# Sample state steps: both query groups ahead of both outer-product groups, and one bank wait per product

**Profiler page.** One profiled execution on the slowest core, in us unless ns is written; L12 is line 12 of the kernel. 1 busy time (PEld: TensorE's weight loads), 2 busy tenths in 40 slices (PEclk: granted clock), 3 DMA queues, 4 the chain that ended last, 5 costly groups with the idle time before them and its releaser, 6 DMA issues.

```text
span 1608.6 us, 24729 instructions
## 1 busy us (share of the span) xinstructions
PE 1566.0 (97%) x9910; PEld 1078.0 (67%) x9910; DVE 870.1 (54%) x1808; ACT 274.4 (17%) x566; POOL 58.4 (4%) x105
## 2 busy tenths in 40 slices
PE   6999999999999999999999999999999999999997
PEld 3899887765798544444459999877659965444443
DVE  2676764565652444334558777656476434334436
ACT  3110000112200431111131100011120033111111
POOL 0000000001001100000000000000010001000000
PEclk9999999999999999999999999999999998999999
DMA  9734675488943799999983355535896338999993
GB/s 398 309 122 158 230 285 222 168 351 335 408 150 118 305 397 421 422 420 421 424 339 139 129 190 229 210 140 228 323 418 225 145 131 327 412 421 421 421 421 140
DMA packets 49842, 461.41 MB, mean 287 GB/s; under 512 B 6000, under 2 KB 6256, under 8 KB 10176
## 3 DMA queue, kind: packets, MB, share of 16 engines
q1 hardware_dynamic: 44656, 414.38, 64.6%
q10 hardware_dynamic: 3456, 37.75, 5.6%
q0 software_dynamic: 1616, 7.69, 1.2%
HBM read 415.88 MB, written 43.91 MB: 286 GB/s over the span
## 4 chain that ended last, share of the span: by engine, by line
PE 84%; issue 6%; DMA 5%; DVE 2%; ACT 1%; POOL 1%; DVEq 0%; SPq 0%; ACTq 0%; POOLq 0%
PE ps L797 84%; DMA ring<-stream 2%; DMA state_sample_out<-ring 2%; ACT work L1252 1%; DMA ovd<-sorted_rows 0%; DVEq L1514 0%; DVE rope L1570 0%; POOL sorted_rows L763 0%; DMA cst<-consts 0%; DMA sorted_rows<-work,packed_rows 0%; DVE hT L2120 0%; DVE hT L1588 0%; ACT L1252 0%; POOL kzm L741 0%; POOL rstd L709 0%
## 5 line engine op out<-in xcount | busy, mean ns | idle before, releaser
L797 PE MATMUL ps<-ring,work 128*64 128x512 f32 x1536 | 339.7, 597 | 3.0 <-ACT work L1252 2.6
L797 PEld LDWEIGHTS ps<-ring,work 128*64 128x64 f32 x1536 | 112.4, 137 | 213.1 <-issue 211.5
L797 PE MATMUL ps<-work,ring 128*128 128x160 f32 (+2 forms) x1600 | 231.4, 308 | 0.0
L1252 ACT ACTIVATE work<-ps 128x256 f32<-128x256 f32 (+5 forms) x238 | 101.8, 442 | 737.6 <-PE ps L797 737.1
L797 PEld LDWEIGHTS ps<-work,ring 128*128 128x128 f32 x1600 | 217.5, 191 | 13.4
L797 PE MATMUL ps<-ring,hT 128*32 128x128 f32 (+2 forms) x1776 | 171.4, 313 | 4.0 <-ACT hT L1252 4.0
L797 PE MATMUL ps<-hT,ring 128*128 128x160 f32 (+2 forms) x1024 | 169.9, 321 | 2.7 <-DMA ring<-stream 2.7
L797 PEld LDWEIGHTS ps<-hT,ring 128*128 128x128 f32 x1024 | 149.3, 191 | 20.0 <-DMA ring<-stream 4.4
L797 PE MATMUL ps<-work 128*128 128x288 f32 (+3 forms) x608 | 152.2, 393 | 3.4 <-DVE hT L2094 2.6
L797 PEld LDWEIGHTS ps<-ring,hT 128*32 128x32 f32 (+1 forms) x1776 | 126.8, 132 | 41.9 <-issue 28.6
L797 PEld LDWEIGHTS ps<-work 128*128 128x128 f32 (+1 forms) x608 | 100.7, 186 | 53.9 <-issue 26.9
(11 more groups left out here) (220 smaller groups left out, 1167.6 us busy)
## 6 DMA issues: line engine op xcount, KB each, us to landing
ring<-stream SPq DMA_DIRECT2D x194, 1024.0 KB, 10.6
ring<-stream SPq DMA_DIRECT2D x95, 2048.0 KB, 8.9
state_sample_out<-ring ACTq DMA_DIRECT2D x16, 2048.0 KB, 9.1
state_out<-prm ACTq DMA_DIRECT2D x8, 512.0 KB, 4.2
work<-sorted_rows SPq DMA_DIRECT2D x6, 512.0 KB, 5.0
prm<-params SPq DMA_DIRECT2D x1, 2608.5 KB, 27.5
prm<-params POOLq DMA_DIRECT2D x1, 2608.5 KB, 15.5
cst<-consts SPq DMA_DIRECT2D x1, 1651.0 KB, 20.9
```

The source lines that it names most:

```text
L797: return nc.tensor.matmul(out, lhsT, rhs, start=start, stop=stop, **k)
L1252: return act.activation(out, in_, func, **k)
```

**Old kernel.**

- median of 3 runs: 1609.17 us (1607.76 to 1609.87)
- profiled execution, its own time: 1610.22 us
- its span, first to last instruction: 1608.6 us
- mean granted clock of TensorE: 0.993
- TensorE busy: 1566.0 us, 97%
- VectorE busy: 870.1 us, 54%
- ScalarE busy: 274.4 us, 17%
- state steps: 8 in each layer, first at 301.2 us, last at 1186.8 us

**Task.**

```
xi = exp(log_g[:, None] * (idx + 1.0))
zeta = exp(log_g[:, None] * (chunk - 1.0 - idx))
cross = einsum("bhtd,bhde->bhte", qi, r) * xi
r_new = r * chunk_decay + einsum("bhsd,bhse->bhde", ki * zeta, vi)
```

**Change tried.** Before, a state step was: query products of half 0, outer products of half 0, query products of half 1, outer products of half 1. After it, both halves of query products come first, then the wait for `kzm`, then both halves of outer products. And where each half of outer products first waited for all its four banks and then issued its four products, each product now waits for its own bank just ahead of it.

```
                         def outer(dt):
                             for h in range(HEADS):
-                                wait_free(pe, (l, step, f"{dt}{h}"))
-                            for h in range(HEADS):
                                 key = (l, step, f"{dt}{h}")
+                                wait_free(pe, key)
                                 made(mm(ps[bank(key)][:, :], kzm[32 * h:32 * h + 32, i % 2, dt * P:dt * P + P],
                                         vrs[32 * h:32 * h + 32, :], True, True), key)
...
                             for h in range(HEADS):
                                 last = mm(out[32 * h:32 * h + 32, :], qm[:, i, 2 * h + dt, :], state[:, h, dt, :],
                                           False, i == NB - 1 and dt == 1, skip_group_check=True)
-                            if i == NB - 1 and dt == 1:
-                                made(last, (l, "ysample"))
-                            if dt == 0:
-                                pe.wait_ge(kzm_ready, l * NB + i + 1)
-                            outer(dt)
+                        if i == NB - 1:
+                            made(last, (l, "ysample"))
+                        pe.wait_ge(kzm_ready, l * NB + i + 1)
+                        outer(0)
+                        outer(1)
```

**After the run.** Change in run time: +0.39%.

| | before | changed |
|---|---|---|
| median of 5 runs | 1609.17 us (1607.76 to 1611.25) | 1616.63 us (1613.66 to 1616.84) |
| ratio, 95% interval | | 1.0039 (1.0028 to 1.0051) |
| profiled execution, its own time | 1610.22 us | 1615.3 us |
| its span | 1608.6 us | 1613.7 us |
| first state step to `gb` 1, layer 0 and 1 | 114.01 and 114.24 us | 116.80 and 116.80 us |

A forecast was written before the change was run, and what follows sets the result against it. TensorE, busy for 97% of the span, was taken as the bound. Steps 0 to 3 in both layers (8 x 0.74 = 5.9) and steps 4 to 7 (1.1) added 7.0 us, giving a median of 1616.2 us, range 1612.3 to 1619.8.

The forecast's parts named there:

- Cover taken away: In a state step, the second query group hid bank "00"'s round trip through VectorE, with about 0.2 us to spare.
- Query products together, 0.14 saved: In each state step, both query groups joined take 1.85 us instead of 1.00 each, saving 0.14 us.
- Outer products together, 0.21 saved at most: In each state step, two outer groups of 1.07 us each, joined, would take 1.93, saving 0.21 us.
- The bank's round trip, 0.74 a step: Product "13" waits for VectorE to free bank "00"; next work at 4.88 us instead of 4.14, 0.74 more a step.
- Waits between products at nothing: In the first outer group, the four single waits are read ahead and cost zero on the path in most steps.
- Steps 5 to 7 late by 1.17: At the end of step 7, the next work starts at 412.31 instead of 411.14, 1.17 us late.
- `gb` 1 swallows 1.40 and 1.64, so 0.6 and 0.5 stay: Behind step 7, the wait for weights absorbs most of steps 4 to 7's 1.91 us; 0.6 and 0.5 stay by layer.
- The load slips by 0 to 0.74 beyond steps 0 to 3: The weight load for `gb` 1 slips 0 to 0.74 us: its store starts 0.74 later but shares a busy queue.
- Rival 1: State steps: "13" would not wait, only the savings count; 3.5 us faster, 1605.7 us; chance 0.05.
- Rival 2: State steps: savings and waits nearly balance, a step costing under 0.35 us more; 1609 to 1612 us; chance 0.10.
- Rival 3: Before `gb` 1 the slip isn't swallowed, 1.91 us a layer stays; 9.7 us slower, 1618.9 us; chance 0.15.
- Rival 4: In outer groups, waits stop four tiles running side by side; some 6 us a step, near 1700 us; chance 0.02.

The follow-up runs named there:

- e2: Kernel before, old order kept, but each product waits for its own bank just ahead of it; ratio 1.0000, step 4.13 us.
- e1: Changed kernel with the four waits of each half put back ahead of its outer products; ratio to before 1.0050, step 4.92 us.
- e9: Changed kernel in which VectorE takes bank "01" before bank "00"; ratio to the kernel before 1.0094, step 5.45 us.
- e5: Changed kernel without tile "00", every other tile kept on its old bank; ratio to the kernel before 0.9999, step 3.78 to 4.03 us.
- e3: Changed kernel without tile "00", which moved later tiles to other banks; ratio to the kernel before 1.0048, step 3.78 to 4.07 us.
- e7: Kernel before, with the store of state 4 issued ahead of ScalarE's scaling for `y` 0; ratio 0.9980, step 4.13 us.
- e4: Kernel before without tile "00", which moved later tiles to other banks; ratio 1.0036, step 4.13 us.
- e6: Kernel before without tile "00", every other tile kept on its old bank; ratio 0.9994, step 4.13 us.

**Why the prediction was right, and where its terms were off.**

The forecast, 1616.2 us and slower, met the median, 1616.63. The mechanism was right; several terms were too large, and the closeness of the total owes something to chance: the stretches say 5.35 us, the sum said 7.0, the ratio says 6.3 (4.5 to 8.2), and the medians 7.5.

- *Cover taken away.* Right. e2 and e1 split it from the waits, e9 moved it.
- *Query products together, 0.14 saved.* 1.85 us measured; right.
- *Outer products together, 0.21 saved at most.* Three and four side by side, joined, took 1.96 to the next load in e5 (1.93 in step 4), against the 1.93 worked out and 1.07 each apart. This bounds the joined groups from above and no more, for what follows a step takes the bank of `"01"`, and in e5 that one comes free only 1.16 + 0.69 = 1.85 us after the outer products start. The rule of the Trainium skill, "TensorEngine Tiling (Array Packing)", Tiling Modes, that a change of tiling mode drains TensorE, agrees with this row and with the query groups. The saving exists, 0.3 us a step, but not in the kernel with eight tiles: there `"13"` waits longer than the drains cost.
- *The bank's round trip, 0.74 a step.* 0.67 measured. The path from the first outer group to the lone load was 1.90, forecast 1.92. The mis-sized term is the lone product: 1.05 us to the next work, where I took the 1.10 of four. 8 x 0.07 is 0.5 us of the sum.
- *Waits between products at nothing.* Right where no bank is awaited (e2, steps 0 to 5). In steps 6 and 7 I added two waits at 0.11 behind the awaited bank, and this failed: in step 7 the six loads of the last three products pass in 0.31 us, as fast as any group. The reading of the `mixs` row as a price of a wait was wrong.
- *Steps 5 to 7 late by 1.17.* 0.84 measured, counted from the start of step 5: 0.67 for step 5, 0.13 for step 6, 0.03 for step 7. ScalarE's copies slip by 0.85, the 0.86 forecast. They end at 405.43, the loads start at 405.48, and the next work follows 1.07 later. So of the miss in step 6, 1.06 forecast and 0.80 measured, the two waits of 0.11 are nearly all.
- *`gb` 1 swallows 1.40 and 1.64, so 0.6 and 0.5 stay.* It swallowed 1.41 and 1.65 of 1.51: 0.10 stays in layer 0, and layer 1 even gets 0.14 back. The price of the wait was right, the lateness of what came was too high.
- *The load slips by 0 to 0.74 beyond steps 0 to 3.* Failed. Steps 0 to 3 slipped 2.7 us and the store of state 4 was issued 3.4 later, but the load behind it landed only 1.8 later, counted from the first state step; e5 shows the same from the other side. It didn't bind here, as TensorE came later.
- *The rest of the kernel passes it on.* Right. Outside the two stretches the profile after is 0.25 us shorter than the one before. Over all ten profiled kernels with their banks kept, that part takes 1377.4 to 1380.6 us, on average 1379.4 with the new order and 1379.0 with the old.
- *Rivals.* Rival 1 (faster) fails with the named load; e5, without the wait, isn't faster either: what the steps save goes to step 6 and to the wait of `gb` 1. Rival 2 (near balance) fails with the 0.67 us a step, where it needed less than 0.35. Rival 3 fails with the gap before `gb` 1. Rival 4 fails with e2, 4.13 us a step.
- *Signs named for the profile.* Takes 3.0 us into the step and the lone load at 3.8: seen. The next work came at 4.8, not 4.9. "Some twelve" new waits for VectorE's state line: twelve, but only on the weight loads; on the products there are none.

What no run shows is eight tiles in the new order with no bank shared within a step: e3 and e5 get there by leaving a tile out.

**What to carry to other kernels.**

Ahead of joining groups, look for what the middle group covers: here it lay between a product and the next write into the same bank, and covered a round trip through VectorE of 1.9 us. The round trip is read from three rows (product start to take, length of the take, release to load), and its slack in the old order tells whether the new one can pay. And a wait for a load further on decides how much of a loss or a gain remains, so look for it before multiplying by the number of steps; moving one store to remove such a wait was worth 0.2% here (e7), where the joined order, even rid of its own wait, gave nothing that could be measured (e5).

**What the runs showed of the hardware that I had not expected.**

- From the load to the next work, a lone held row tile of 32x128 with 512 columns takes 1.05 us (changed kernel), four held side by side 1.10 (e1), and four that nothing holds 1.07 (kernel before, 322.59 to 323.66). The products of a group start 7 ns apart, and in the held group of four the first starts 0.03 after its load.
- Waits that are already met cost nothing measurable between products: 4.13 us a step with or without them (e2), and six loads in 0.31 us right behind ScalarE's release in step 7.
- The trace hides a wait inside a group of tiles. The passes of `"10"`, `"11"` and `"12"` start at 323.55 and 323.98, with loads at 323.12 and 323.55, while `"13"` still waits for its bank; they stand before it in the program, and since their ends are modelled, no idle time shows on the products.
- Leaving out one product in eight made the kernel 0.4% slower (e4, 1.0036), for no reason in the work: only the banks of later tiles had moved. With the banks held it was 0.9994 (e6).
